# Moving the sums of the weight blocks from VectorE to GpSimd in a one-core encoder step

### What does this kernel compute?

```python
def swiglu(h, i, W):
    return (jax.nn.silu(h @ W['w_ffn_gate'][i]) * (h @ W['w_ffn_up'][i])) @ W['w_ffn_down'][i]
...
        h = rmsnorm(x, g[2]) * (1 + sc2) + sh2
        x = x + gt2 * rmsnorm(swiglu(h, i, W), g[3])
```

### What does the change do?

The sums go to GpSimd. `sum_w` moves into GpSimd's queue, one call for each tile, with four instructions of 512 elements instead of three on VectorE (the one of 2 x 512 is split), a drain of the engine between dependent ones, and waits of its own: on the products of the slot's earlier tile, or, for the second tile of a group, on the end of `down`. VectorE's calls go. The first `low_w` of a tile, which overwrites the blocks that S4 reads, now waits for `ws_sum` too. In GpSimd's queue the sums of tiles 0 and 1 stand ahead of the reload of `x_first`, those of tile 5 ahead of its store in layer 0, those of tile 6 ahead of the token stores in layer 1.

```diff
+            def sum_w(layer, f):
+
+                i = w_slot(f)
+                w = w_raw4[i]
+                F = NFF * layer + f
+                first = f - GROUPS[group_of(f)][0]
+                if first > 1:
+                    pool.wait_ge(ws_pe, PRODUCTS * (F - 1))
+                elif first == 1 and f > 1:
+                    pool.wait_ge(dn_pe, 48 * layer + 16 * group_of(f))
+                elif F and first == 0:
+                    pool.wait_ge(ws_pe, PRODUCTS * F)
+                pool.wait_ge(wu_loaded[i], 32 * w_fills(layer, f))
+                nc.gpsimd.tensor_tensor(w[:, S1], w[:, A21], w[:, A22], ALU.add)
+                pool.wait_ge(wg_loaded[i], 32 * w_fills(layer, f))
+                pool.drain()
+                for dst, x in ((A21, A21), (S2, S1)):
+                    op = nc.gpsimd.tensor_tensor(w[:, dst], w[:, x], w[:, A11], ALU.subtract)
+                op.then_inc(ws_sum, 1)
+                pool.drain()
+                nc.gpsimd.tensor_tensor(w[:, S4], w[:, A12], w[:, S2], ALU.subtract).then_inc(ws_sum, 1)
...
+                sum_w(layer, 0)
+                sum_w(layer, 1)
                 pool.wait_ge(ws_pe, PRODUCTS * NFF * layer + 4)
                 pool.wait_ge(spilled, 64 + 96 * layer)
                 pool.dma_start(x_first[:, :, :], x_cols(0)).then_inc(x_third, 16)
-                if layer == 0:
-                    pool.wait_ge(x_new, 4)
-                    pool.dma_start(x_cols(0), x_first[:, :, :]).then_inc(spilled, 16)
-                else:
-                    for b in range(3):
-                        pool.wait_ge(yt_read, 2 * b + 2)
-                        token_store(pool, b, stored)
+                for f in range(2, NFF):
+                    if layer == 0 and f == 6:
+                        pool.wait_ge(x_new, 4)
+                        pool.dma_start(x_cols(0), x_first[:, :, :]).then_inc(spilled, 16)
+                    if layer and f == 7:
+                        for b in range(3):
+                            pool.wait_ge(yt_read, 2 * b + 2)
+                            token_store(pool, b, stored)
+                    sum_w(layer, f)
...
-            def sum_w(layer, f, part):
-
-                i = w_slot(f)
-                w = w_raw4[i]
-                if part == 0:
-                    dve.wait_ge(wu_loaded[i], 32 * w_fills(layer, f))
-                    V.tensor_tensor(w[:, S1], w[:, A21], w[:, A22], ALU.add)
-                if part == 1:
-                    dve.wait_ge(wg_loaded[i], 32 * w_fills(layer, f))
-                    dve.drain()
-                    V.tensor_tensor(w[:, A21:S2 + 1:S2 - A21], w[:, A21:S1 + 1:S1 - A21], w[:, A11:A11 + 1].to_broadcast([128, 2, HK * 128]),
-                                    ALU.subtract).then_inc(ws_sum, 1)
-                if part == 2:
-                    dve.drain()
-                    V.tensor_tensor(w[:, S4], w[:, A12], w[:, S2], ALU.subtract).then_inc(ws_sum, 1)
-
             def low_w(layer, f, part):
 
                 i, F = w_slot(f), NFF * layer + f
                 dve.wait_ge(ws_hi, 2 * F + part + 1)
+                if part == 0:
+                    dve.wait_ge(ws_sum, 2 * F + 2)
...
                 if f > a:
                     last_sum(layer, f - 1)
-                if more:
-                    sum_w(layer, f + 1, 0)
                 if f > a:
                     gated(layer, f - 1)
-                if more:
-                    sum_w(layer, f + 1, 1)
-                    sum_w(layer, f + 1, 2)
...
                         read_down(layer, g, 2 * j + 1)
-                        if j in (1, 2, 3):
-                            sum_w(layer, b, j - 1)
```

More of the change, by code:

```diff
@@ L3177, in ffn @@
                         low_t(layer, 2)
-                        sum_w(layer, 0, 0)
-                        sum_w(layer, 0, 1)
-                    if j == 6:
-                        sum_w(layer, 0, 2)
                     if j == 7:
```

1 line of the change is left out of this document (removed).

### What did one profiled run look like?

The page is one execution under the profiler, slowest core; times in us unless marked ns, Lnnn a source line. Parts: engine busy times, 40 slices in busy tenths (PEclk is TensorE's granted clock), DMA queues, the critical chain, the costliest instruction groups (busy, mean ns, idle before and its releaser), DMA issues.

```text
span 2811.2 us, 44867 instructions
## 1 busy us (share of the span) xinstructions
PE 2692.1 (96%) x17882; PEld 2502.4 (89%) x17882; DVE 1585.2 (56%) x2677; ACT 1224.1 (44%) x2170; POOL 77.1 (3%) x130
## 2 busy tenths in 40 slices
PE   6898999999999999999989999999999999999998
PEld 4655999898999999999978888887989999999997
DVE  4365454536556966667634444444465568575674
ACT  5454433335634422333644545455565344332243
POOL 0000000000000000000010000000000000000000
PEclk9999999999999999999999999999999999999998
DMA  9477111034445332223421111111344443222232
GB/s 337 132 279 273 32 40 33 27 128 126 126 139 146 103 97 74 78 73 110 126 85 48 48 48 54 50 49 31 120 132 128 139 131 111 88 76 83 69 97 98
DMA packets 382524, 292.60 MB, mean 104 GB/s; under 512 B 27853, under 2 KB 362629, under 8 KB 375797
## 3 DMA queue, kind: packets, MB, share of 16 engines
q1 hardware_dynamic: 370180, 236.18, 27.6%
q0 software_dynamic: 12144, 53.62, 5.4%
HBM read 262.88 MB, written 32.09 MB: 105 GB/s over the span
## 4 chain that ended last, share of the span: by engine, by line
PE 86%; ACT 6%; DVE 4%; issue 2%; DMA 1%; ACTq 1%; DVEq 0%; SPq 0%; POOL 0%
PE psum L979 8%; PE psum L981 7%; PE psum L980 7%; PE psum L1442 7%; PE psum L1443 7%; PE psum L1444 7%; PE psum L1541 4%; PE psum L1542 4%; PE psum L1543 4%; PE psum L989 3%; PE psum L990 3%; PE psum L991 3%; PE psum L1154 3%; PE psum L1172 3%; PE psum L1142 3%; PE psum L1609 2%
## 5 line engine op out<-in xcount | busy, mean ns | idle before, releaser
L979 PE MATMUL psum<-h_hi,w_hi 128*128 128x352 f32 x1104 | 378.5, 343 | 15.7 <-DVE h_lo L2503 7.1
L981 PE MATMUL psum<-h_hi,w_lo 128*128 128x352 f32 x1104 | 361.6, 328 | 0.0
L980 PE MATMUL psum<-h_lo,w_hi 128*128 128x352 f32 x1104 | 360.9, 327 | 0.0
L1442 PE MATMUL psum<-h_hi,w_hi 128*128 128x352 f32 x1056 | 341.7, 324 | 0.5 <-DVE w_lo L2923 0.5
L1443 PE MATMUL psum<-h_lo,w_hi 128*128 128x352 f32 x1056 | 338.8, 321 | 0.0
L1444 PE MATMUL psum<-h_hi,w_lo 128*128 128x352 f32 x1056 | 338.5, 321 | 0.0
L979 PEld LDWEIGHTS psum<-h_hi,w_hi 128*128 128x128 f32 x1104 | 213.0, 193 | 27.2 <-issue 18.4
L3118 DVE TENSOR_TENSOR f_lo<-f_raw,f_hi 128x1024 fp32r<-128x1024 f32 (+1 forms) x128 | 152.3, 1191 | 137.4 <-ACT f_hi L2243 137.4
L1541 PE MATMUL psum<-fp_hi,d_hi 128*128 128x352 f32 x704 | 227.4, 323 | 0.0
L1542 PE MATMUL psum<-fp_lo,d_hi 128*128 128x352 f32 x704 | 226.6, 322 | 0.0
L1543 PE MATMUL psum<-fp_hi,d_lo 128*128 128x352 f32 x704 | 226.4, 322 | 0.0
(11 more groups left out here) (436 smaller groups left out, 5718.6 us busy)
## 6 DMA issues: line engine op xcount, KB each, us to landing
ada_m<-in_w_ada SPq DMA_DIRECT2D x20, 2048.0 KB, 7.8
w_raw<-in_w_ffn_gate SPq DMA_DIRECT2D x88, 256.0 KB, 3.2
w_raw<-in_w_ffn_up SPq DMA_DIRECT2D x88, 256.0 KB, 3.3
d_raw<-in_w_ffn_down SPq DMA_DIRECT2D x72, 256.0 KB, 3.2
f_raw<-in_w_ffn_gate SPq DMA_DIRECT2D x80, 192.0 KB, 2.6
f_raw<-in_w_ffn_up SPq DMA_DIRECT2D x80, 192.0 KB, 2.7
f_raw<-in_w_ffn_down SPq DMA_DIRECT2D x64, 192.0 KB, 2.5
f_raw<-in_w_ffn_down SPq DMA_DIRECT2D x80, 128.0 KB, 2.5
```

What stands on the lines that cost most here:

```text
L979: nc.tensor.matmul(out, wh[:, k], hi[:, k, c], start=(k == 0), stop=False)
L980: nc.tensor.matmul(out, wh[:, k], lo[:, k, c], start=False, stop=False)
L981: last = nc.tensor.matmul(out, wl[:, k], hi[:, k, c], start=False, stop=(k == kt - 1))
L1442: nc.tensor.matmul(out, w_hi4[i][:, part, k], hi[:, k], start=k == 0, stop=False)
```

### How long did it take before?

| what | value |
| --- | --- |
| median of 3 runs | 2817.01 us (2816.38 to 2818.22) |
| the profiled execution | 2812.95 us |
| its span, first to last instruction | 2811.2 us |
| its mean granted TensorE clock | 0.983 |
| TensorE busy | 2692.1 us, 96% |
| VectorE busy | 1585.2 us, 56% |
| ScalarE busy | 1224.1 us, 44% |
| GpSimd busy | 77.1 us, 3% |

### What did the forecast say?

TensorE was taken to bound the kernel, busy 96% of the span. Relief of -1.6 us and first-tile stalls of +3.2 us gave +1.6 us: 2817.01 + 1.6 = 2818.6 us, range 2814.5 to 2829.

### Did it help?

New time over old: 1.0042, so close to no change.

The change makes the kernel slower: 2827.75 us median (2822.42 to 2831.60, 8 runs) against 2815.72 us (2809.69 to 2818.22, 8 runs) of the kernel before. The ratio is 1.0042, with a 95% interval of 1.0030 to 1.0055, so about 12 us are lost (8 to 15). The forecast was +1.6 us. The profiled execution of the changed kernel has a span of 2822.3 us, 11.1 more than that of the kernel before.

A forecast was written before the change was run, and what follows sets the result against it.

The forecast's parts named there:

- The price of a sum: One GpSimd sum of 512 elements: 1.3 us, geometric middle of 0.69 (VectorE's time) and 2.4 (three memset-like passes).
- The first tile of a layer: First signal after 4.0 instead of 2.0 us; TensorE stalls 1.35 us in layer 0, 1.85 in layer 1: plus 3.2 us.
- The relief: TensorE's idle time on weights of the seven products, mostly late low halves, goes in both layers: minus 1.6 us.
- All of this at nothing: GpSimd's queue: delayed x_first reload and store, token stores, one setup instruction before the first sum, SP's loads: no cost.
- Group starts and ordinary tiles: Longer chain from weights to low halves costs nothing; ordinary tiles keep slack of 3.1 and 2.3 us at the two low halves.
- the rival of a GpSimd too slow: Ordinary tiles: over 2.0 us an operation, second low halves come late; at 2.4 us, about 2855 us in all; chance 0.08.
- The rival of the two engines shutting each other out: GpSimd's sums keep fp_lo out at the ends of the first two groups, four places: plus 10.4 us, 2829.0; chance 0.12.
- One of the prediction's own signs of being wrong: On VectorE, a gating or fp_lo longer than 0.89 us would show the prediction wrong.
- The likeliest case, no change: Whole kernel within 5.6 us of before: chance 0.77, of it 0.62 for the forecast and 0.15 for the relief alone.
- B: Theory after the measurement, not the prediction: ahead of tile 1 the weights-to-low-halves chain is 2 us longer, without slack; 2.8 us.

The follow-up runs named there:

- echo_memset: Kernel before, plus nine unneeded GpSimd memsets of 128 x 512 when the weights of layer 0's first tile land: 2816.59 us, one run.
- f1_vector: Changed kernel with the sums of each layer's second weight tile (tile 1) back on VectorE: ratio 1.0035 to the kernel before.
- longer: Changed kernel, first sum of every tile from 8 on made twice in layer 0, four times in layer 1, with drains: 2861.21 us, one run.
- echo_sums: Kernel before, plus four unneeded two-input GpSimd operations when the weights of layer 0's first tile land: 2817.52 us, one run.
- x_behind: Changed kernel with GpSimd's reload of x_first behind the first sum of tile 3, its store behind that of tile 6: ratio 1.0094 to the kernel before.
- reload_sp: Changed kernel, reload of x_first in SP's queue behind tile 3's up-weights, store between last drain and S4 of tile 6: ratio 1.0035 to the kernel before.
- x_ahead_s4: Changed kernel, reload and store of x_first between the last drain and S4 of tiles 3 and 6: ratio 1.0046 to the kernel before.

### Where the prediction was right and where it was wrong, point by point

- **The price of a sum** was right: 1.3 us forecast, 1.29 to 1.30 measured wherever VectorE reads nothing beside it, and 3.98 us from weights to the first signal at tile 1 of layer 0 (929.64 to 933.62), forecast 4.0. The mean is 1.51 us (265 us for 176 operations), since many run beside VectorE. The hit was luck: 1.3 is the middle between two bounds, and the upper one holds a slip (four times 222 ns is 0.89 us and not 0.8, which makes 2.7 and a middle of 1.35); a memset of 512 elements took 0.51 us in `echo_memset`, so it grows less with the elements than the bound took it to.
- **The first tile of a layer** was right in place and size: 1.35 and 1.85 us forecast, 1.1 and 1.8 us in the trace, and gone in layer 0 when the sums went back (`f1_vector`).
- **The relief** of 1.6 us didn't show: other waits on low halves took its place.
- **"All of this at nothing"** is the step that failed, twice. For the reload and the store of `x_first` the prediction asked when their data is needed or ready and not what else is under way when they run. The reload's delay was worked out, but the loads that SP issues next were not set beside it: those of tile 2 landed 7.9 us after their issue in place of 5.4. And tile 6, whose load was late before the change as well, was counted as an ordinary tile with 2.3 us of slack, where the longer chain had none. That is part C. And for the sums of tile 0 it priced only a setup instruction, as GpSimd had been idle there. What VectorE does at that moment was never looked at, although the rival had named the danger. There two operations of 1.62 us took 2.71 and 2.56, and TensorE's stage 2.1 and 3.8 us more. That is part A, the largest of the three.
- **Group starts and ordinary tiles** cost nothing, as said, but on 1.0 us of slack and not 2.3. The term that was too small is GpSimd's chain, by the 1.1 us that the pair of L895 is held up. So the rival of a GpSimd too slow was nearer than its 8%: by this slack it would decide at some 1.6 us for an operation rather than at 2.0 (an estimate, 1.29 and a third of 1.0). And more than half of a lateness stays per tile: in `longer` the low halves come 0.4 and 3.3 us late by this count (1.45 and 4.35 less 1.0), and a tile behind the first of its group grows by some 0.35 and 2.1 us.
- **The rival of the two engines shutting each other out** had the right mechanism and the right sign, at the wrong place. At the group ends, where it was priced, `fp_lo` still starts 3.35 us into the down stage, as before (3.33), and is stretched by 0.16 us:

```profile
1026.32 1.05 DVE L2983 TENSOR_TENSOR fp_lo<-up_pair,fp_hi 128x704 fp32r<-128x704 f32 x1 [0.86 <-ACT fp_hi L2173]
```

  It was priced where one short operation of VectorE meets the sums; it decided where two long ones in a row do, ahead of an `f_lo` that TensorE had no slack for. One of the prediction's own signs of being wrong, a gating or `fp_lo` longer than 0.89 us, came true: the 44 gatings take 1.12 us on average and the 44 `fp_lo` 1.05.
- **The time** lay inside the range by luck: the range reached to 2829 for 10.4 us at four group ends where nothing was lost, and the 12 us came from other places. The likeliest case, no change, had 0.77 and was wrong. Of the 12 us, A made about 5, B 2 and C 2 when taken out alone (9 together), and all when taken out together. By the intervals of the two times that each share is the difference of, a share is uncertain by 4 to 5 us, so that only A is clear of it; that B and C exist is shown by the waits that went. The sum is known to some 3 us.

### What carries over to other kernels?

Work that is moved to an idle engine runs at a new moment: list what every other engine does in that moment; if the engine is GpSimd, above all operations of VectorE with two inputs from SBUF, and what TensorE's slack is behind them. When a queue gets more work, ask of each DMA behind it not only when its data is needed but which loads it will now meet. Look for loads that are late already, too: slack that is counted in an ordinary tile isn't there. And the gain of unloading an engine that is not the bound is bounded by the waits on it, 1.6 us here, while the places where it can lose are many.

### What did the runs show of the hardware?

- Four GpSimd additions and two VectorE operations with both inputs in SBUF alternate by whole instructions (`echo_sums`): 1.62 became 2.71 us and 1.30 became up to 2.49, while VectorE operations with one input in PSUM, where TensorE leaves its sums, kept their 0.87 to 0.89 us beside the same sums. Copies on GpSimd (0.61 us alone) hold VectorE up as well, memsets (0.51 us each) don't.
- A drain on GpSimd behind a DMA that GpSimd issued holds until that transfer is through: 7.55 us for 1.4 MB, and at six places the next operation started 0.18 to 0.19 us after the landing. An operation without a drain follows at once, 0.95 us after the issue.
- The setup ahead of GpSimd's first sum (two instructions, 0.1 us each) ran 165 us before that sum, right behind the last store of `x`; whether it costs more where no idle time follows, no run here shows.
- Loads of 2 x 256 KB land 3.7 to 4.2 us after their issue when alone, and 5.3 to 8.0 us (up to the operation that waits for them) when a 1.4 MB transfer from another queue is under way.
- After a pause of TensorE of 2.2 us the granted clock was 0.59 for the next 4.2 us; after one of 1.3 us it stayed at 1.00.
- At a granted clock of 1.00 the same matmuls of the first stage's down part have two paces, 158.9 and 161.1 ns on average (once, in `x_behind`, 160.0), and in every execution here the pace of this stage changed at a pause of TensorE or not at all: a pause of 1.3 us was followed by the slower one (changed kernel, layer 0), one of 1.2 us by the faster one (`reload_sp`, layer 0), and one of 1.8 us left it as it was (`x_ahead_s4`, layer 0). Over the stage this is 1.2 us, for which no wait is to be seen.
